# Half of an embedding projection taken at the start of a fused decoder layer, with the input in strips

### What is the reference?

```python
for i in range(DEPTH):                               # DEPTH 1, SEQ 256, D_MODEL 1024
    u = rms_norm(h, g_mix[i])
    z = u @ w_in[i]                                  # 1024 x 3088
    gq, gk, gv, gg, ga, mq, mk, mv = jnp.split(z, split_points, axis=-1)
    ...
    o_gla = rms_norm(o_gla, g_gla_out[i]).transpose(0, 2, 1, 3).reshape(B, S, GLA_V_W)
    o_gla = o_gla.astype(x.dtype) * jax.nn.silu(gg)
    ...
    h = h + jnp.concatenate([o_gla, o_moba.astype(x.dtype)], axis=-1) @ w_out[i]
    f = rms_norm(h, g_ffn[i]) @ w_up[i]
    h = h + jnp.square(jax.nn.relu(f)) @ w_down[i]
    gate = jax.nn.sigmoid(rms_norm(h, g_ple_gate[i]) @ w_ple_gate[i])
    e = rms_norm(p[i] @ w_ple_proj[i], g_ple_emb[i])  # p 256 x 256, w_ple_proj 256 x 1024
    h = h + gate * e
```

### What was edited?

Loads: p comes first, then the first column half of `w_pp` in two pieces, then x in four column strips of 256 columns (1 KB rows), each followed by the two 128-row blocks of the first group's weights that belong to it. The low-rank gate's 16 columns are loaded with those weights.

TensorE's start: 3 matmuls on zeros, the transposes of p, those of the gains and positions, 2 matmuls on zeros, then the first half of the embedding's projection, with the first strip's transposes inside it. The other strips' transposes stand between the products of group 0. Only the second half of the projection is left at the old place, so the halves after it are numbered one lower. The first half's result is copied from PSUM to `e_first`, and later from there to `e`.

Attention: the SiLU steps come earlier in ScalarE's and VectorE's order. The output norm multiplies by the gate first and by the norm's factor after, in two tiles.

```diff
+            nc.sync.dma_start(p_sb[:, :, :], p.rearrange("(t p) c -> p t c", p=P)).then_inc(p_in, 16)
+            for k in range(2):
+                nc.sync.dma_start(pp_raw[:, k, :], w_pp[k * P:(k + 1) * P, 0:NW]).then_inc(pp_in[k], 16)
+            load_strip(0)
+            nc.sync.dma_start(raw_g0[:, 0:1, :], first_group(0, 1)).then_inc(first_raw, 16)
+            nc.sync.dma_start(raw_g0[:, 1:2, :], first_group(1, 1)).then_inc(raw_ready[0], 16)
+            for b in range(1, STRIPS):
+                load_strip(b)
+                nc.sync.dma_start(raw_g0[:, 2 * b:2 * b + 2, :], first_group(2 * b, 2)).then_inc(raw_ready[b], 16)
...
+            act.wait_ge(p_T, 1)
+            nc.scalar.activation(p_hi[:, :, :], ps[:, 0, :].rearrange("p (k s) -> p k s", k=2), ACT.Copy).then_inc(p_hi_ready, 1)
+            for k in range(2):
+                act.wait_ge(pp_in[k], 16)
+                nc.scalar.activation(pp_hi[:, k, :], pp_raw[:, k, :], ACT.Copy).then_inc(pp_hi_ready, 1)
             act.wait_ge(gains_ready, 1)
             high_transposed(0, 0)
...
+            split(2)
+            act.wait_ge(pp_first_done, 1)
+            nc.scalar.activation(e_first, ps[:, 2:4, :], ACT.Copy).then_inc(pp_first_copied, 1)
             high_transposed(0, 3)
...
+            dve.wait_ge(first_raw, 16)
+            nc.vector.tensor_copy(w_hi[:, 0, 0:NW], raw_half(0)[:, 0, :]).then_inc(first_w_hi, 1)
+            dve.wait_ge(first_act_hi, 1)
+            first_low(0).then_inc(first_act_lo, 1)
+            dve.wait_ge(first_w_hi, 1)
+            nc.vector.tensor_tensor(w_lo[:, 0, 0:NW], raw_half(0)[:, 0, :], w_hi[:, 0, 0:NW].bitcast(F32),
+                                    ALU.subtract).then_inc(first_w_lo, 1)
...
-            link(nc.vector.tensor_reduce(ss_o[:, :], o_squares.rearrange("p (m d) -> p m d", d=DV), AXIS_X, ALU.add))
+            gated(0).then_inc(o_gated, 1)
+            for b in range(2):
+                dve.wait_ge(o_sq, b + 1)
+                last = nc.vector.tensor_reduce(ss_o[:, 4 * b:4 * b + 4], o_squares[:, b * NW:(b + 1) * NW].rearrange("p (m d) -> p m d", d=DV),
+                                               AXIS_X, ALU.add)
+                link(last)
             mean_eps(ss_o[:, :], ss_o[:, :], DV, o_ms)
-            split(26)
+            gated(1).then_inc(o_gated, 1)
...
             pe.wait_ge(zeros_ready, 1)
+            warm_up(WARM_UP[0])
+            pe.wait_ge(ident_ready, 1)
+            pe.wait_ge(p_in, 16)
+            for k in range(2):
+                for t in range(T):
+                    mm = nc.tensor.transpose(ps[:, 0, (k * T + t) * P:(k * T + t + 1) * P], p_sb[:, t, k * P:(k + 1) * P], ident[:, :])
+            mm.then_inc(p_T, 1)
...
+            warm_up(WARM_UP[1])
+            for k in range(2):
+                pe.wait_ge(p_hi_ready, 1)
+                pe.wait_ge(pp_hi_ready, k + 1)
+                pp_terms(k, p_hi, pp_hi)
+                pe.wait_ge(p_lo_ready, 1)
+                pp_terms(k, p_lo, pp_hi)
+                pe.wait_ge(pp_lo_ready, k + 1)
+                mm = pp_terms(k, p_hi, pp_lo)
+                if k == 0:
+                    strip_transposes(0)
+            mm.then_inc(pp_first_done, 1)
+            pe.wait_ge(first_act_hi, 1)
+            pe.wait_ge(first_w_hi, 1)
+            first_terms(0, act_hi, w_hi, True)
+            pe.wait_ge(first_act_lo, 1)
+            first_terms(0, act_lo, w_hi, False)
+            strip_transposes(1)
...
-            first_product(0, 0, 0)
+            strip_transposes(2)
             first_product(1, 0, 0, j=1)
-            w_in_half(2)
+            strip_transposes(3)
+            first_product(2, 0, 0, j=2)
...
-            w_in_half(24)
             pe.wait_ge(o_ready, 2)
             for hd in range(HEADS):
                 for t in range(T):
                     c = ((hd % 2) * T + t) * P
                     mm = nc.tensor.transpose(ps[:, 4 + hd // 2, c:c + P], o_gla[:, t, hd * DV:(hd + 1) * DV], ident[:, :])
             mm.then_inc(oT_done, 1)
-            w_in_half(25)
-            pe.wait_ge(pp1_copied, 1)
+            w_in_half(24)
+            pe.wait_ge(pp_copied, 1)
```

More of the change, by code:

```diff
@@ L45 @@
 EPS = 1e-6
-WARM_UP = 9
+WARM_UP = (3, 2)
+STRIP = 256
+STRIPS = D // STRIP
 HALF = 1024
 RAW, PAIRS = 8, 4
+G0_COLS = LOWRANK + NW
 C_GQK, C_GV, C_GG, C_GA, C_MQ, C_MK, C_MV = 0, 512, 1024, 1536, 1552, 2064, 2576
@@ L54 @@
 H_PP = 4 * 5
-H_GROUP = [0, 4, 8, 12, 16, H_PP + 2]
+H_GROUP = [0, 4, 8, 12, 16, H_PP + 1]
 H_OUT = H_GROUP[5] + 4
@@ L78, with group_bank, strip_place @@
 T_BANK = [4, 4, 0]
+def group_bank(i, t):
+    return t if i == 5 else 2 * (i % 2) + t
+def strip_place(i, kt):
+    return (7, 0) if (i, kt) == (0, 1) else (T_BANK[i] + kt // 2, kt % 2)
 def build(nc, x, p, positions, g_mix, w_in, w_a2, b_a, g_gla, g_mq, g_mk, w_out, g_ffn, w_up, w_down,
@@ L213, in build @@
             sem("o_done"), sem("o_sq"), sem("o_ms"), sem("o_rough"), sem("o_ready"), sem("oT_done"))
-        pp0_copied, pp1_copied, e_ready = sem("pp0_copied"), sem("pp1_copied"), sem("e_ready")
+        o_gated = sem("o_gated")
+        pp_in = [sem(f"pp_in{k}") for k in range(2)]
+        pp_hi_ready, pp_lo_ready, pp_first_done, pp_first_copied = (
+            sem(n) for n in ("pp_hi_ready", "pp_lo_ready", "pp_first_done", "pp_first_copied"))
+        pp_copied, e_ready = sem("pp_copied"), sem("e_ready")
         h_ready, cols_done, piece_done = sem("h_ready"), sem("cols_done"), sem("piece_done")
@@ L240, in load @@
                 if v >= RAW:
-                    sp.wait_ge(lo_done, v - RAW + 1)
+                    sp.wait_ge(lo_done, max(v - RAW + 1, H_GROUP[1]))
                 nc.sync.dma_start(raw_slot(v, src.shape[1]), src).then_inc(raw_ready[v % RAW], 16)
[L244 to L263, removed]
@@ L265, in _, with load_strip, first_group @@
-            for t in range(T):
-                nc.sync.dma_start(h[:, t, :], x[t * P:(t + 1) * P, :]).then_inc(x_in[t], 16)
-            for i, n0 in enumerate(GROUP_COLS):
+            def load_strip(b):
+                c = slice(b * STRIP, (b + 1) * STRIP)
+                nc.sync.dma_start(h[:, :, c], x[:, c].rearrange("(t p) n -> p t n", p=P)).then_inc(x_in[b], 16)
+            def first_group(k0, kn):
+                return w_in[k0 * P:(k0 + kn) * P, C_GA:C_GA + G0_COLS].rearrange("(k p) n -> p k n", p=P)
@@ new lines, in _ @@
+            load(H_GROUP[1], cols_half(w_in, 0, GROUP_COLS[1]))
+            nc.sync.dma_start(inv_b[:, :], inv_freq.partition_broadcast(P)).then_inc(inv_in, 16)
+            for j in range(1, 4):
+                load(H_GROUP[1] + j, cols_half(w_in, 2 * j, GROUP_COLS[1]))
+            for r in range(2):
+                nc.sync.dma_start(a2[r * LOWRANK:(r + 1) * LOWRANK, :], w_a2).then_inc(a2_in, 16)
+            nc.sync.dma_start(g_mq_b[:, :], g_mq.partition_broadcast(P)).then_inc(bc_in, 16)
@@ L268, in _ @@
+            for i in range(2, 6):
                 if i == 5:
                     nc.sync.dma_start(g_ple_b[:, :], g_ple.partition_broadcast(P)).then_inc(ple_in, 16)
-                    for n in range(2):
-                        load(H_PP + n, cols_half(w_pp, 0, n * NW))
+                    load(H_PP, cols_half(w_pp, 0, NW))
                 for j in range(4):
-                    load(H_GROUP[i] + j, cols_half(w_in, 2 * j, n0))
-                    if i == 0:
-                        small_loads(j)
+                    load(H_GROUP[i] + j, cols_half(w_in, 2 * j, GROUP_COLS[i]))
@@ L346, in _ @@
             high_transposed(0, 2)
+            split(2)
+            act.wait_ge(pp_first_done, 1)
+            nc.scalar.activation(e_first, ps[:, 2:4, :], ACT.Copy).then_inc(pp_first_copied, 1)
             high_transposed(0, 3)
-            split(2)
-            act.wait_ge(ga_in, 16)
+            act.wait_ge(first_raw, 16)
+            act.wait_ge(raw_ready[3], 16)
             act.wait_ge(ga_zeros, 1)
@@ L355, in _ @@
                                      accum_out=ss[:, t:t + 1]).then_inc(ss_ready, 1)
+            split(4)
             act.wait_ge(consts, 1)
@@ L360, in _ @@
             nc.scalar.activation(ga_T[:, :], ps[0:2 * LOWRANK, 4, 0:SEQ], ACT.Copy).then_inc(ga_copied, 1)
-            act.wait_ge(p_T, 1)
-            nc.scalar.activation(p_hi[:, :, :], ps[:, 2, :].rearrange("p (k s) -> p k s", k=2), ACT.Copy).then_inc(p_hi_ready, 1)
-            split(4)
+            split(5)
             act.wait_ge(trig_arg, 1)
@@ L436, in _ @@
             nc.scalar.activation(silu_log, silu_nabs, ACT.Ln, bias=one[:, 0:1]).then_inc(gg_log, 1)
+            softmax_exp(0)
+            split(21)
+            act.wait_ge(gg_logsig, 1)
+            nc.scalar.activation(silu_nabs, silu_log, ACT.Exp).then_inc(gg_sig, 1)
+            softmax_exp(1)
+            split(22)
             group_out(4)
@@ L440, in _ @@
             act.wait_ge(half_used, H_PP + 1)
[L441 to L443 removed]
+            nc.scalar.activation(e[:, :, NW:D], ps[:, 2:4, :], ACT.Copy).then_inc(pp_copied, 1)
```

(152 more changed lines are left out.)

128 lines of the change are left out of this document (70 added, 58 removed).

### What does the profiler show before the change?

How to read it: one execution, slowest core, us unless ns; L and a number is a source line. 1 busy time by engine, 2 the same in 40 slices (tenths; PEclk the granted TensorE clock), 3 DMA queues, 4 the chain that set the end, 5 groups by cost and what they waited for, 6 DMA issues and landing times.

```text
span 331.1 us, 4750 instructions
## 1 busy us (share of the span) xinstructions
PE 324.9 (98%) x1711; PEld 273.3 (83%) x1711; DVE 223.0 (67%) x318; ACT 182.9 (55%) x258; POOL 23.2 (7%) x33
## 2 busy tenths in 40 slices
PE   8999999999999999999999999999999999999995
PEld 4788888887878889988888888888888888888884
DVE  2878899677885488767547565575475655756863
ACT  3785965578545637645553555355535553635841
POOL 4032440000700000000000000000000000000000
PEclk9999999999999999999999999999999999999999
DMA  7797676743425363764755665657556666560002
GB/s 261 252 394 261 191 232 178 254 133 132 153 88 185 111 187 132 244 195 156 222 195 170 210 191 179 199 158 220 198 168 212 190 193 184 159 213 18 0 34 95
DMA packets 27326, 59.13 MB, mean 179 GB/s; under 512 B 3448, under 2 KB 4528, under 8 KB 27312
## 3 DMA queue, kind: packets, MB, share of 16 engines
q1 hardware_dynamic: 27296, 58.93, 55.3%
q10 hardware_dynamic: 16, 0.00, 0.0%
HBM read 57.88 MB, written 1.05 MB: 178 GB/s over the span
## 4 chain that ended last, share of the span: by engine, by line
PE 92%; DVE 2%; SPq 2%; DMA 2%; ACT 1%; issue 0%
PE ps L974 18%; PE ps L978 18%; PE ps L975 18%; PE ps L1242 16%; PE ps L1244 8%; PE ps L1221 4%; DMA w_raw<-in_w_in 2%; PE ps L1301 1%; PE ps L1302 1%; PE ps L1300 1%; DVE w_lo L561 1%; PE ps L1002 1%; PE ps L996 1%; ACT w_hi L306 1%; PE ps L1155 1%; PE ps L1079 1%
## 5 line engine op out<-in xcount | busy, mean ns | idle before, releaser
L864 DVE TENSOR_TENSOR w_lo<-w_raw,w_hi 128x1024 fp32r<-128x1024 f32 x56 | 68.5, 1225 | 57.3 <-ACT w_hi L515 57.1
L515 ACT ACTIVATE w_hi<-w_raw 128x1024 fp32r<-128x1024 f32 x56 | 59.3, 1061 | 75.2 <-PE ps L1244 40.1
L561 DVE TENSOR_TENSOR w_lo<-w_raw,w_hi 128x1024 fp32r<-128x1024 f32 x50 | 63.6, 1281 | 25.1 <-ACT w_hi L306 24.9
L306 ACT ACTIVATE w_hi<-w_raw 128x1024 fp32r<-128x1024 f32 x50 | 52.6, 1058 | 33.9 <-PE ps L978 32.0
L1242 PE MATMUL ps<-act_hl,w_hi 128*128 128x512 f32 x224 | 70.4, 396 | 0.0
L974 PE MATMUL ps<-w_hi,mix_hi 128*128 128x512 f32 x160 | 62.6, 391 | 0.0
L975 PE MATMUL ps<-w_lo,mix_hi 128*128 128x512 f32 x160 | 62.4, 390 | 0.0
L1244 PEld LDWEIGHTS ps<-act_hl,w_lo 128*128 128x128 f32 x224 | 42.1, 188 | 9.8
L978 PE MATMUL ps<-w_hi,mix_lo 128*128 128x512 f32 x160 | 50.0, 390 | 0.0
L1244 PE MATMUL ps<-act_hl,w_lo 128*128 128x256 f32 x224 | 44.1, 278 | 0.0
L974 PE MATMUL ps<-w_hi,act_hl 128*128 128x512 f32 x100 | 40.6, 406 | 0.2 <-DVE w_lo L561 0.2
(11 more groups left out here) (223 smaller groups left out, 353.7 us busy)
## 6 DMA issues: line engine op xcount, KB each, us to landing
w_raw<-in_w_up SPq DMA_DIRECT2D x32, 512.0 KB, 4.0
w_raw<-in_w_down SPq DMA_DIRECT2D x32, 512.0 KB, 4.2
w_raw<-in_w_in SPq DMA_DIRECT2D x24, 512.0 KB, 5.4
w_raw<-in_w_out SPq DMA_DIRECT2D x8, 512.0 KB, 3.6
w_raw<-in_w_ple_gate SPq DMA_DIRECT2D x8, 512.0 KB, 3.9
h<-in_x SPq DMA_DIRECT2D x2, 512.0 KB, 4.0
w_raw<-in_w_ple_proj SPq DMA_DIRECT2D x2, 512.0 KB, 4.7
out<-z SPq DMA_DIRECT2D x3, 256.0 KB, 2.0
```

The costliest lines, as they stand in the source:

```text
L306: nc.scalar.activation(w_hi[:, v % PAIRS, :], w_raw[:, v % RAW, :], ACT.Copy).then_inc(hi_done, 1)
L515: nc.scalar.activation(w_hi[:, v % PAIRS, :], w_raw[:, v % RAW, :], ACT.Copy).then_inc(hi_done, 1)
L561: nc.vector.tensor_tensor(w_lo[:, v % PAIRS, :], w_raw[:, v % RAW, :], w_hi[:, v % PAIRS, :].bitcast(F32), ALU.subtract).then_inc(lo_done, 1)
L864: nc.vector.tensor_tensor(w_lo[:, v % PAIRS, :], w_raw[:, v % RAW, :], w_hi[:, v % PAIRS, :].bitcast(F32), ALU.subtract).then_inc(lo_done, 1)
```

### How fast was the old version?

| | before |
|---|---|
| median of 3 runs, us | 332.79 |
| the profiled execution, us | 332.8 |
| its span, us | 331.1 |
| TensorE matmul busy (PE) | 324.9 us, 98% |
| TensorE weight load busy (PEld) | 273.3 us, 83% |
| VectorE busy (DVE) | 223.0 us, 67% |
| ScalarE busy (ACT) | 182.9 us, 55% |
| share of the chain that ended last: PE | 92% |
| bytes moved, mean rate | 59.13 MB, 179 GB/s |

### What did the forecast say?

The prediction took TensorE to bound the kernel almost everywhere. Moved work worth 3.4 us less a 2.2 us later group 0 gave 1.2 us gained, less 0.1 us for short waits: 331.7 us, range 330.5 to 333.5.

### Faster or slower?

The edit hardly moved the run time (+0.35%).

The changed kernel takes 333.87 us (median of 15 runs, 332.97 to 334.85), the kernel before 332.78 us beside it (15 runs, 332.19 to 333.77). The ratio is 1.0035, with a 95% interval of 1.0026 to 1.0045: slower by 0.35%, some 1.1 us. The profiled execution took 333.9 us, with a span of 332.2 us against 331.1 us.

A forecast was written before the change was run, and what follows sets the result against it.

The forecast's parts named there:

- Work moved to the start: TensorE's first microseconds: one half of the embedding's projection (2.8 us) and four transposes of p (0.65 us) leave the later stream, together 3.4 us.
- Group 0 of the input projection: TensorE's start: the moved projection half ends near 9.2 us, so group 0's products begin 0.3 us later than 8.88 us.
- the strongest way to the other side: Start: gaps between five zero matmuls keep twelve matmuls slow, 2.5 us more, 334.1 us; slower by over 0.2% had chance 0.27.
- the likeliest case: Whole kernel: 331.7 us, with the projection near 5.7 to 9.2 us; faster by over 0.2% had chance 0.53.
- The other twelve transposes of x: Group 0: twelve transposes, formerly all before its products, are still to do, 1.9 us; with 0.3 us, 2.2 us later.
- 0.1 us for short waits: Start of TensorE's stream: 0.1 us taken off the gain for short waits on the finer pieces.
- nothing counted in the attention: Attention: one half fewer covers the output norm, VectorE's shorter chain should balance the missing 2.8 us; no net effect counted.
- Output norm: one half fewer to cover it, balanced by less work on VectorE: Output norm: VectorE drops a copy, a split and two multiplications, which should balance the missing 2.8 us of cover.
- Data no later than now: Loads at the start: about 1.3 MB needed, against 1.22 MB moved by 5.5 us at 222 GB/s; p's transposes at 3.5 us.

### Why was the prediction wrong?

Forecast was 331.7 us (330.5 to 333.5), 1.1 us faster. Measured was 333.87 us against 332.78 us, 1.1 us slower. **The main cause: the work taken to the start fell into TensorE's slow pace, so the start gained only 0.3 us (a loss of 1.5 us), while the reordering behind it made TensorE wait for VectorE (a loss of 1.3 us).** With six matmuls on zeros at the start instead of three, and nothing else, the changed kernel took 332.44 us. With only the input projection's eighth half matrix of weights put back behind the products of the linear attention's decays, where it stood before, it took 332.79 us. With both it took 331.15 us, ratio 0.9952 (0.9939 to 0.9966) to the kernel before. Without these two losses the change gains 1.7 us, more than the 1.1 us that was forecast.

- *Work moved to the start, one half of the embedding's projection and four transposes of p: 3.4 us.* Right in kind, a little large (2.8 and 0.65 us, which add up to 3.45). The half's old place gave back 3.1 us, 0.4 us of which came from the output norm's new order, where a wait of 0.2 us disappeared; the four transposes of p gave 0.5 us. That makes 3.2 us.
- *Group 0 of the input projection, its first four half matrices, begins 0.3 us later than the 8.88 us before.* This is the first step that failed: it began at 10.92 us, 2.04 us later. The moved half of the embedding's projection was to run from 5.7 to 9.2 us at the fast pace. It ran from 6.13 to 10.92 us. Its first six matmuls came some 0.43 us apart (1.2 GHz), the other six 0.23 us (2.4 GHz). With the pause before p filled by zeros, all twelve went at 0.23 us and group 0 began at 9.46 us. The forecast named the slow pace as the strongest way to the other side, for all twelve matmuls and 334.1 us (its own terms give 334.2). Half of it came true; the likeliest case was built without any of it, and the range ended at 333.5 us, below that price. That the time came out near 334.1 us is partly luck, as the other loss, behind the start, was not in that price. TensorE had been busy with zeros from 1.27 to 5.22 us in the kernel before; in the changed one it had nothing from 2.7 to 3.75 us.
  The Trainium skill, in "TensorE: Matmul & The Clock Gate", section "Wait — 56ns, not 53.3ns?", gives 426.7 ns from start to start for 512 columns on the cold array; the trace agrees with 0.43 us. For the warm array it gives 215.7 ns; the float32 matmuls here stood 0.23 us apart, and the measured distance counts.
- *The other twelve transposes of x, 1.9 us.* Too large: a strip's four took 0.44 us out of the stream (0.35 us themselves, the rest in the first matmuls behind them), twelve 1.3 us. With everything, the first three halves of group 0 ended 2.91 us later, where 2.2 us was forecast, while the moved work was worth 3.2 us: a net gain of 0.3 us instead of 1.2 us. With six zeros they ended at 19.08 us, 1.47 us later than before, a net gain of 1.7 us.
- *0.1 us for short waits, and nothing counted in the attention.* The second step that failed. The change also moved the eighth half ahead of the products of the decays, and the transpose of the other norms' gains in among them. The forecast did not follow what VectorE does meanwhile. TensorE waited 0.4 us for that half's low part, and VectorE stood idle 1.81 us for the gains, after which TensorE waited 0.5 us for `inv_dec` from VectorE. With the eighth half put back, the transposes of the decayed q and k came 1.3 us earlier: 0.64 us was won by the transposes of q, 0.62 us behind them. With only VectorE's copy of those gains moved behind its mean of squares of q, the second part alone came back (0.62 us), and the kernel took 333.10 us.
- *Output norm: one half fewer to cover it, balanced by less work on VectorE.* Right: its transposes had no wait any more. But the second softmax normalisation, which was put ahead of the states' update on VectorE, made TensorE wait 0.3 us for the states. With it put back alone, the stretch from the states' products to those with the masked scores fell from 4.38 to 3.90 us and the kernel took 332.92 us. What it gives on top of the other two edits was not run.
- *Data no later than now.* Half right. Up to 5.5 us the queues moved 175 GB/s instead of 222, and p's transposes began at 3.75 us, not 3.5. Yet with six zeros group 0 began 1.46 us earlier from the same loads, so they did not set its start in the changed kernel.

### What carries over to other kernels?

Work taken into the first microseconds must be priced at the pace that TensorE has there, here 0.43 us a matmul instead of 0.23. Try to keep TensorE busy until the real work comes: three more matmuls on zeros, over a pause of 1 us, were worth 1.4 us here. When a half matrix or a transpose changes place, ask which engine waits for it in its own order: here a stop of 1.81 us on VectorE did not show as a wait of TensorE at that place, but as 0.5 us some 20 us later. And compare the starts of the same products in both traces: the account by landmarks shows a loss that busy shares of 98% hide.

### What did the runs show of the hardware?

The moment at which TensorE's pace rises differs from one execution to the next, with the same instructions in front of it. With six zeros and the eighth half in its old place, five of six executions took 331.0 to 331.2 us and one 333.14 us. That one was traced, and the first eight matmuls of the moved projection are slow in it. With the same six zeros and the changed kernel's order, the trace has no slow one. The kernel before has it too: its 16 transposes of x took 2.59 us in one trace, and 1.94 us in the trace of the kernel before with only the SiLU, softmax and output norm steps changed, whose start is the same program:

```profile
5.72 1.94 PE L1015 MATMUL ps<-ident,h 128*128 128x128 f32 x16 [0.38 <-DMA h<-in_x]
9.18 2.08 PE L1009 MATMUL ps<-w_hi,act_hl 128*128 128x512 f32 x8 [1.52 <-ACT w_hi L307]
```

There the products waited 1.52 us for ScalarE's rounding of the first weights, which had waited 0.69 us for their load, and three halves were done at 17.60 us, as in the other trace (17.61). So nothing came of the faster pace: it takes useful work that can start in the first 9 us to turn it into time. The Trainium skill, in "TensorE: Matmul & The Clock Gate", section "What's actually happening", says that the same kernel can measure 6, 11 or 14 cold matmuls. The two traces with six zeros, eight slow matmuls of the projection in one and none in the other, agree that the number varies.

The 15 runs of the changed kernel spread over 1.9 us, the 11 runs with six zeros instead of three over 0.45 us. That the moment of the rise makes this spread is likely but not shown: of each kernel one execution was traced, and the 333.14 us one has no trace of a faster execution of its own kernel beside it.
